# Output projection of a hybrid gMLP and attention layer: eight tile products per block against Strassen's seven, float32 on eight Trainium2 cores

## The edit

The four blocks of a core form two pairs (blocks 0 and 1, blocks 2 and 3). For each pair, `y @ w_out` is a 2 x 2 block product (two token blocks, two halves of k, two halves of the columns) and is made by Strassen's seven products of 128 x 512 by 512 x 512 (tokens x k x columns). The factors on the token side are blocks and sums of blocks, built by VectorE and split per product. The factors on the weight side are quarters of `w_out` and four sums of quarters; the sums are built in DRAM in each core, by four copies of 1 MB from DRAM to DRAM (SyncE's queue) and four accumulating transfers (GpSimd's queue), and then loaded as 1 MB pieces. Each weight factor is split once and used for pair 0 and pair 1 in a row. Products are combined partly by accumulating in a PSUM bank, partly by additions on VectorE (`sum_steps`, `sum_sums`, `sum_y`). The output comes out in the order of blocks 1, 3, 0, 2. The gain's two column halves are scaled with opposite signs. The diff is cut to its core:

```diff
+    w_sums = {j: nc.dram_tensor(f"w_sum_{j}", [KH * P, HALF], F32, kind="Internal") for j in (4, 5, 6, 7)}
...
+        PRODUCTS = [(1, 0), (1, 1), (7, 0), (7, 1), (6, 0), (6, 1), (5, 0), (5, 1), (4, 0), (4, 1), (3, 0), (2, 0),
+                    (3, 1), (2, 1)]
...
+        W_PLACE = {1: 6, 7: 7, 6: 4, 5: 5, 4: 2, 2: 6, 3: 7}
+        w_raw = {j: wo_raw[:, place] for j, place in W_PLACE.items()}
+        w_lo = {j: wo[:, place] for j, place in W_PLACE.items()}
+        w_hi = {1: wo_11_hi, 7: wo_step_hi, 6: wo[:, 0], 5: wo[:, 1], 4: wo[:, 3], 2: wo_11_hi, 3: wo_step_hi}
+        W_ORDER = (1, 7, 6, 5, 4, 2, 3)
...
+        PIECES = [(1, HALF, D, (5, 0)), (3, HALF, D, (5, 1)), (1, 0, HALF, (4, 0)), (3, 0, HALF, (4, 1)),
+                  (0, HALF, D, (3, 0)), (0, 0, HALF, (2, 0)), (2, HALF, D, (3, 1)), (2, 0, HALF // 2, (2, 1)),
+                  (2, HALF // 2, HALF, (2, 1))]
+        FINISHED = PART_ORDER = (1, 3, 0, 2)
+        OUT_CHUNKS = [(t, a, e) for t in FINISHED for u, a, e, _ in PIECES if u == t]
         BESIDE = len(OUT_CHUNKS) - 2
...
+                if (g, i) == (U, PAIRS - 1):
+                    sp.dma_start(w_sums[5].ap(), W_DRAM[1, 1]).then_inc(first_w_copied, 16)
+                    sp.dma_start(w_sums[7].ap(), W_DRAM[2, 2]).then_inc(first_w_copied, 16)
+                if (g, i) == (ZB, PAIRS - 1):
+                    sp.dma_start(w_sums[6].ap(), W_DRAM[2, 2]).then_inc(last_w_copied, 16)
+                    sp.dma_start(w_sums[4].ap(), W_DRAM[2, 1]).then_inc(last_w_copied, 16)
...
+            def load_w(j):
+                if j in w_sums:
+                    sp.wait_ge(w_added[j], 16)
+                    source = w_sums[j].ap().rearrange("(k p) c -> p k c", p=P)
+                else:
+                    source = W_QUARTERS[{1: (1, 1), 2: (2, 1), 3: (2, 2)}[j]]
+                sp.dma_start(w_raw[j], source).then_inc(wo_in[j], 16)
+
+            for i, j in enumerate((1, 7, 6, 5)):
+                sp.wait_ge(w_used, PAIRS * ZB + i + 1)
+                load_w(j)
+            sp.wait_ge(attended, OWN)
+            for t in range(2):
+                sp.dma_start(xs[:, t, :], x_rows[t + 1]).then_inc(xs_in[t], 16)
+            sp.wait_ge(w_used, PAIRS * ZA + 3)
+            load_w(4)
+            sp.wait_ge(multiplied, nth(1, 1) + 1)
+            load_w(2)
+            sp.wait_ge(multiplied, nth(7, 1) + 1)
+            load_w(3)
+            sp.wait_ge(multiplied, nth(6, 1) + 1)
+            for t in range(2, OWN):
+                sp.dma_start(residual(t), x_rows[t + 1]).then_inc((late_in, xs_in[1])[t - 2], 16)
...
+            def add_w(j, source, ready=()):
+
+                pool.wait_ge(first_w_copied if j in (5, 7) else last_w_copied, 32)
+                for other in ready:
+                    pool.wait_ge(w_added[other], 16)
+                pool.dma_start(w_sums[j].ap(), source, accum_op=ALU.add, max_dma_last_dim=8192).then_inc(w_added[j], 16)
...
             mask_probs(0)
+            add_w(5, W_DRAM[1, 2])
+            add_w(7, W_DRAM[1, 2])
             mask_probs(1)
+            add_w(6, w_sums[5].ap(), (5,))
             power_ln()
+            add_w(4, w_sums[6].ap(), (6,))
             mask_probs(2)
             bias_v(0)
...
                 if t < 2:
                     pe.wait_ge(o_read, OWN)
+                elif t == 2:
+                    wait_factor(pe, 2, 0)
+                    wait_summed(pe, 3, 0)
                 else:
-                    pe.wait_ge(yt_lo_set, 2 * (t - 2) + 2)
+                    wait_factor(pe, 4, 0)
+                    wait_summed(pe, 5, 0)
 
                 pe.wait_ge(z_used, t + 1)
-                for k in range(4):
+                for k in range(KH):
                     last = turn(turn_y_banks[t % 2][:, k * P:(k + 1) * P], u_act[:, t, k * P:(k + 1) * P])
                 last.then_inc(y_turned, 1)
...
+            def multiply(j, p, target, columns, first):
+
+
+                for k in range(KH):
+                    if p == 0 and k % 2 == 0:
+                        wait_w_lo(pe, j, k // 2)
+                    for part, w in ((0, 0), (0, 1), (1, 0)):
+                        ins = pe.matmul(target, factor(j, p, part)[:, k, :], (w_hi, w_lo)[w][j][:, k, columns],
+                                        start=first and k == part == w == 0, stop=k == KH - 1 and part == 1,
+                                        skip_group_check=not first)
+                ins.then_inc(multiplied, 1)
+
+            def project_y():
+                whole = slice(0, HALF)
+                for j, p in PRODUCTS:
+                    wait_factor(pe, j, p)
+                    if j == 1:
+                        multiply(j, p, first_banks[p], whole, True)
+                    elif j == 7:
+                        if p == 1:
+                            pe.wait_ge(proj_read, OWN * ZA)
+                        multiply(j, p, step_banks[p], whole, True)
+                    elif j == 6:
+                        if p == 1:
+                            pe.wait_ge(proj_read, OWN * ZA)
+                        multiply(j, p, sum_banks[p], whole, True)
+                    elif j == 5:
+                        pe.wait_ge(sums_summed, p + 1)
+                        multiply(j, p, sum_banks[p], whole, False)
+                    elif j == 4:
+                        pe.wait_ge(steps_summed, p + 1)
+                        multiply(j, p, step_banks[p], whole, False)
+                    elif j == 3:
+                        pe.wait_ge(y_summed, p + 1)
+                        multiply(j, p, sum_banks[p], whole, False)
+                    else:
+                        pe.wait_ge(first_copied, p + 1)
+                        if p == 0:
+                            multiply(j, p, first_banks[p], whole, False)
+                        else:
+                            early, last = slice(0, HALF // 2), slice(HALF // 2, HALF)
+                            pe.wait_ge(y_gained_set, GAIN_ORDER.index(5) + 1)
+                            multiply(j, p, early_bank[:, early], early, True)
+                            multiply(j, p, first_banks[p][:, last], last, False)
+                    if (j, p) == (1, 0):
+                        turn_y(2)
+                        turn_y(3)
...
-            at(116, turn_y, 0)
-            at(123, turn_y, 1)
+            at(117, turn_y, 0)
+            at(117, turn_y, 1)
...
-            turns = {(2 * (t - 1), 1): [lambda t=t: turn_y(t)] for t in range(2, OWN)}
-            for o in range(len(OUT_CHUNKS)):
-                project_y(o, turns)
+            project_y()
...
+            split_w(1)
             gate_silu()
             copy_attention(3)
-            split(WO, 0)
             leave(ZA, 0)
-            split(WO, 1)
-            split(WO, 2)
-            turned_hi(0, 1)
+            factor_hi(1, 0)
+            factor_hi(1, 1)
             leave(ZA, 1)
-            split(WO, 3)
-            turned_hi(0, 0)
-            turned_hi(1, 1)
+            split_w(7)
+            factor_hi(7, 0)
+            factor_hi(7, 1)
+            factor_hi(2, 0)
+            factor_hi(4, 0)
             leave(ZA, 2)
-            split(WO + 1, 0)
-            turned_hi(1, 0)
-            split(WO + 1, 1)
+            factor_hi(5, 0)
+            split_w(6)
+            factor_hi(6, 0)
+            factor_hi(3, 0)
+            split_w(5)
             leave(ZA, 3)
-            split(WO + 1, 2)
-            split(WO + 1, 3)
-            for o, (t, a, e) in enumerate(OUT_CHUNKS):
+            copy_first(0)
+            factor_hi(4, 1)
+            factor_hi(2, 1)
+            factor_hi(5, 1)
+            factor_hi(6, 1)
+            copy_first(1)
+            split_w(4)
+            factor_hi(3, 1)
+            split_w(2)
+            split_w(3)
+            for o in range(len(PIECES)):
                 square_y(o)
...
+            def sum_factor(j, p):
+                a, b = 2 * p, 2 * p + 1
+                wait_place(dve, j, p)
+                target = factor_raw(j, p)
+                if j == 7:
+                    dve.wait_ge(b_gated, b + 1)
+                    ins = dve.tensor_tensor(target, q_t[:, a, :, :], q_t[:, b, :, :], ALU.subtract)
+                elif j == 5:
+                    dve.wait_ge(y_turned, b + 1)
+                    dve.wait_ge(factor_hi_set, HI_ORDER.index((4, p)) + 1)
+                    dve.wait_ge(b_gated, b + 1)
+                    ins = dve.tensor_tensor(target, turned_y(b), q_t[:, b, :, :], ALU.subtract)
+                elif j == 6:
+                    wait_summed(dve, 5, p)
+                    ins = dve.scalar_tensor_tensor(out=target, in0=factor_raw(5, p), scalar=-1.0, in1=q_t[:, a, :, :],
+                                                   op0=ALU.mult, op1=ALU.subtract)
                 else:
-                    source = yb_t[:, t, :, :]
-                dve.tensor_tensor(yt[:, t % 2, 1, 4 * part:4 * part + 4, :], source,
```

(180 more changed lines are left out.)

214 lines of the change are left out of this document (135 added, 79 removed).

## The computation

```python
def hybrid_layer(x, pre_g, w_in, ln_g, ln_b, w_s, b_s, sinks, rel_bias, w_out, post_g):
    h = rms_norm(x, pre_g)                       # x: 1 x 4096 x 1024, float32
    proj = h @ w_in                              # 1024 x 2816
    ...                                          # split into u, v, z, q, k, v, z
    y_a = chunked_spatial_gating(u, vv, ln_g, ln_b, w_s, b_s) * jax.nn.silu(a_z)
    y_b = sliding_window_sink_attention(q, k, v, sinks, rel_bias) * jax.nn.silu(b_z)
    y = jnp.concatenate([y_a, y_b], axis=-1) @ w_out      # 4096 x 1024 @ 1024 x 1024
    return x + rms_norm(y, post_g)
```

## Where the time went without the edit

| what | value |
|---|---|
| timed runs | median 208.58 us, lowest 208.2 us, highest 236.12 us, 3 runs |
| profiled execution, slowest core (core 1) | span 206.9 us; spans of the eight cores 205.0 to 206.9 us |
| PE busy | 198.7 us, 96% of the span |
| DVE (VectorE) / ACT (ScalarE) / POOL (GpSimd) busy | 144.7 / 116.2 / 46.5 us |
| mean granted TensorE clock, per core | 0.992 to 0.996 |
| DMA | 25.78 MB, mean 125 GB/s |
| chain that ended last | PE 93%, DMA 3%, DVE 1% |

### One profiled run, no edit

One profiled execution on the slowest core, in us unless ns is written; L12 is line 12 of the kernel. 1 busy time (PEld: TensorE's weight loads), 2 busy tenths in 40 slices (PEclk: granted clock), 3 DMA queues, 4 the chain that ended last, 5 costly groups with the idle time before them and its releaser, 6 DMA issues.

```text
span 206.9 us, 2749 instructions; the slowest of 8 cores (205.0 to 206.9 us)
## 1 busy us (share of the span) xinstructions
PE 198.7 (96%) x1010; PEld 166.8 (81%) x1010; DVE 144.7 (70%) x250; ACT 116.2 (56%) x218; POOL 46.5 (22%) x44
## 2 busy tenths in 40 slices
PE   7899999999999999999999999999999999999970
PEld 6599888988888878888888888788888788888860
DVE  0678398999988998697599979849624835452423
ACT  4368374738999459935995774395305561411120
POOL 1003000005900900402039926666000000000000
PEclk9999999999999999999999999999999999999996
DMA  5999798296050860000852205891058202323203
GB/s 107 272 286 295 232 306 286 55 276 207 2 105 6 218 182 0 0 3 13 209 183 51 55 2 104 204 235 68 0 78 226 101 3 101 101 101 105 101 0 101
DMA packets 14428, 25.78 MB, mean 125 GB/s; under 512 B 1408, under 2 KB 4544, under 8 KB 14416
## 3 DMA queue, kind: packets, MB, share of 16 engines
q1 hardware_dynamic: 13840, 24.55, 42.9%
q0 software_dynamic: 288, 0.60, 1.7%
q10 hardware_dynamic: 288, 0.46, 0.7%
HBM read 22.99 MB, written 2.62 MB: 124 GB/s over the span
## 4 chain that ended last, share of the span: by engine, by line
PE 93%; DMA 3%; DVE 1%; SPq 0%; issue 0%; ACT 0%; DVEq 0%
PE wide L447 21%; PE proj_a L447 21%; PE proj_b L447 21%; PE wide L511 6%; PE wide L575 4%; PE pv L613 4%; PE pv L514 3%; DMA wq_raw<-in_w_in 3%; PE proj_a L511 2%; PE wide L514 2%; PE wide L491 2%; PE wide L441 2%; PE pv L447 1%; PE pv L441 1%; PE pv L495 1%; PE wide L495 1%
## 5 line engine op out<-in xcount | busy, mean ns | idle before, releaser
L447 PE MATMUL wide<-ring,yt 128*128 128x512 f32 (+1 forms) x216 | 44.7, 367 | 0.0
L447 PEld LDWEIGHTS wide<-ring,yt 128*128 128x128 f32 x216 | 37.2, 189 | 6.8 <-DVE ring L1035 0.3
L447 PE MATMUL proj_b<-ring,xt 128*128 128x512 f32 x144 | 35.6, 394 | 0.0
L1035 DVE TENSOR_TENSOR ring<-ring_raw,ring 128x1024 fp32r<-128x1024 f32 x24 | 29.8, 1260 | 8.1 <-ACT ring L698 7.9
L447 PE MATMUL proj_a<-ring,xt 128*128 128x512 f32 x144 | 35.2, 393 | 0.0
L447 PEld LDWEIGHTS proj_a<-ring,xt 128*128 128x128 f32 x144 | 26.6, 188 | 5.4
L447 PEld LDWEIGHTS proj_b<-ring,xt 128*128 128x128 f32 x144 | 26.5, 188 | 5.3
L698 ACT ACTIVATE ring<-ring_raw 128x1024 fp32r<-128x1024 f32 x24 | 24.4, 1051 | 7.9 <-DMA ring_raw<-in_w_out 7.8
L372 POOL TENSOR_SCALAR_AFFINE_SELECT probs_t<-probs_t 128x512 fp32r<-128x512 f32 x16 | 14.6, 931 | 38.5 <-ACT probs_t L698 35.1
L839 ACT ACTIVATE squares_out<-wide 128x512 f32<-128x512 f32 (+1 forms) x9 | 4.9, 548 | 27.1 <-PE wide L447 27.1
L511 PE MATMUL wide<-xt,wq 128*128 128x512 f32 x54 | 15.3, 392 | 0.0
(11 more groups left out here) (155 smaller groups left out, 338.9 us busy)
## 6 DMA issues: line engine op xcount, KB each, us to landing
ring_raw<-in_w_in SPq DMA_DIRECT2D x16, 512.0 KB, 7.2
ring_raw<-in_w_out SPq DMA_DIRECT2D x8, 512.0 KB, 6.4
wq_raw<-in_w_in SPq DMA_DIRECT2D x6, 384.0 KB, 11.7
xt_raw<-in_x_turned SPq DMA_DIRECT2D x7, 320.0 KB, 9.0
xs<-in_x_rows SPq DMA_DIRECT2D x4, 512.0 KB, 5.4
out<-xs SPq DMA_DIRECT2D x7, 256.0 KB, 2.7
wq_raw<-in_w_in SPq DMA_DIRECT2D x6, 128.0 KB, 6.3
ws_raw<-in_w_spatial SPq DMA_DIRECT2D x1, 512.0 KB, 15.2
```

The source lines that it names most:

```text
L447: ins = pe.matmul(target, stationary(part), moving(w), start=(first and part == 0 and w == 0), stop=(last and part == 1))
L1035: dve.tensor_tensor(ring_part(ring, g, i, 1), ring_part(ring_raw, g, i, 1), ring_part(ring, g, i, 0).bitcast(F32), ALU.subtract).then_inc( ...
```

## Forecast, written ahead of the run

The prediction took PE to bound the output projection: 208.6 - 5.5 (fewer matmuls) + 1.5 (stall before block 3) + 0.6 (tail) = 205.2 us, 80% range 202.6 to 209.0 us.

## On the chip

The edit cost 10.2% of the run time.

The changed kernel takes 229.5 us (median of 4 runs, 228.66 to 230.24), the kernel before 208.39 us beside it (median of 4). The ratio is 1.1022, 95% interval 1.0983 to 1.106: slower by 10%. One of the four runs of the kernel before, at 236.12 us, was in a slower state and is not in the ratio. The experiments further down ran on three chips on which TensorE was granted 0.81 of full speed through the middle of the kernel (0.85 on average, where the two kernels above show 0.99 and 0.95). The kernel before takes 229.04, 228.94 and 229.16 us on them, so each experiment is compared with the kernel before on its own chip and not with the times above; where two edited kernels from different chips are set side by side, the text says so.

What follows compares the result with a forecast made beforehand.

Steps and rivals of the forecast that it cites:

- products taken from PE: Output projection on PE: Strassen's seven products need 168 full matmuls instead of 192, 5.5 us off the path.
- wait of PE before block 3 is turned: After the first product, PE ready at 158.3 us waits for the last block's z, gate near 159.5; 1.5 us allowed.
- tail after PE's last matmul: At the end, an addition and one more piece of 256 columns make the tail 0.6 us longer.
- the outside case: DRAM copies and serial accumulations hold GpSimd's queue and the weights some 8 us: 213 us; slower by over 2%, chance 0.12.
- PE bounds the output projection: From 155.48 to 200.42 us the chain is PE alone: 216 output-projection matmuls plus two groups of transposes.
- 24 fewer matmuls: Output projection: 168 full matmuls instead of 192, at 0.230 us each, take 5.5 us off the path.
- most of the added work of ACT and DVE fits beside PE: Output projection: added splits and factors put DVE close to PE's pace, a product pair in 5.5 us; one place doesn't fit.

## Review

### Why the prediction was wrong

The main cause of the measured loss: GpSimd's queue is worked in order, and the change put two transfers that wait for DRAM sums into it ahead of the layer norm's power and the masks of attention. The first wait took 27.3 us; the power ran 18.7 us late, PE stood for 18 us in all at 100 to 150 us, and the output projection began 21.6 us late. On chips with a lower granted clock (0.85), where the kernel before takes 228.9 to 229.2 us, the changed kernel took 242.75 us, and 227.9 and 227.73 us with those two transfers moved down the queue and all else kept. With the sums alone added to the kernel before, it went from 229.04 to 242.08 us on one chip. At that clock the traffic as such cost nothing (228.3 us with all transfers in the kernel before and no blocking); near full clock that isn't settled.

The steps of the prediction, against the profiled execution of the changed kernel (span 227.1 us, before 206.9 us; the largest term is a delay read off as a whole, with the low clock after the stall in it):

| term | predicted | measured |
|---|---|---|
| products taken from PE | -5.5 us | -5.4 us (44.1 to 38.7 us) |
| wait of PE before block 3 is turned | +1.5 us | +0.6 us |
| wait of the last product for its PSUM bank | not in the sum | +1.8 us |
| tail after PE's last matmul | +0.6 us | +1.5 us |
| later start of the output projection (blocking by the DRAM sums) | no term | +21.6 us |
| sum | -3.4 us | +20.1 us (spans: +20.2) |

- The step that failed is the sum without a term for the DRAM sums. The prediction did describe the mechanism, copies and serial accumulations that hold GpSimd's queue ahead of the power and the weights, but as the outside case, "for some 8 us" and 213 us, with a chance of 0.12 for slower. It was the case that came, and more than twice as large. The kernel before showed what was needed to see it: POOL reached the power at 95.9 us after 7.8 us of waiting for DVE, so that was all the slack. In the changed kernel the last copy was issued at 71.9 us and had 24 us to land before the power was due, behind two accumulations. It took 41.9 us. About 7 us of the wait were not even needed: the third accumulation waits for the copy of sum 4 only because it shares a semaphore with the copy of sum 6.
- That PE bounds the output projection, and what 24 fewer matmuls bring, was right: 12 matmuls of 512 columns take 2.73 us, 0.227 each, and the products sum to 38.7 us.
- That most of the added work of ACT and DVE fits beside PE was right: PE waited for them only at the turning of block 3 (0.6 us) and before the last of the fourteen products. The first of these was smaller than forecast, since the last z came at 179.34 us, just before PE had done the first product.
- The tail was mis-sized, in a place where the prediction counted only additions. DVE is busy for 39.1 of the last 50.0 us, where it was 22.8 of 51.4, and finishes the four blocks in order, each with a round over ACT (sum, square, root, scale). The product before the last was done by 214.4 us, its sum on DVE came at 217.7. So 1.8 us of wait on PE and 1.5 us of tail eat 3.3 of the 5.4 us.
- Without blocking, with the third and fourth accumulation late, the change was worth 0.4 to 0.5% at clock 0.85 (ratios 0.9954 and 0.9959 on two chips). With no sums made at all, single cores at clock 0.99 were 1.5 us faster than the kernel before on the same chip (203.9 against 205.4). That the kernel with its sums keeps this gain at full clock is not shown: in the execution in which two of its cores came nearest to it, at clock 0.984, they took 208.9 and 209.3 us.

The Trainium skill, "TensorE: Matmul & The Clock Gate", section "Architectural detail: the array is 16× 32×32, not 1× 128×128", says of the engines' queues that "GPSIMD is per-Q7 strict FIFO". By that rule the two waits hold the power whatever data they concern, and the trace agrees: 27.3 us of wait, and the power behind it.

### What to carry to other kernels

Before a transfer with a wait goes into an engine's queue, find what stands behind it there and when that is due; issue it at the first place where nothing behind it is urgent, or where its condition is surely met. A transfer that feeds nothing for 60 us can still cost 20 us through the queue it waits in. And price a transfer by its landing beside the other transfers of all eight cores, not by what one of its size took in a quiet stretch.

When an algorithm takes work from the bounding engine and gives it to the others, look at its end as a chain of its own: here the seven products took 5.4 us from PE, and in-order finishing on DVE took back 3.3.

### What the runs showed of the hardware

- Accumulating transfers from DRAM to DRAM are slow in company. Issued at 71 us by all eight cores, with copies beside them, the slower of the first two took 44.6 us to land 1 MB, and the DMA engines were busy 0.92 to 1.02 of the time from 70 to 110 us while moving 127 to 195 GB/s; the window from 150 to 160 us, with loads into SBUF alone, goes far above (295 GB/s at 0.97). GpSimd's queue, by the page of the profile, moves 4.79 MB for 17.6% of the 16 engines' span, SyncE's 31.89 MB for 49.7%: 3.7% per MB against 1.6%. With plain transfers in their place it is 10.8% for the same 4.79 MB.
- The Trainium skill, "Collectives: The Full Stack", section "The bandwidth ceiling: the fold count and why AG ≠ RS ≠ AR", says in its account of ReduceScatter that the add in the DMA engines needs two source reads, where a copy needs one. The drop from 17.6 to 10.8% when the add is left out agrees in direction; by which part of the path it comes no run here separates.
- A small DVE instruction with two inputs from SBUF can be held for as long as POOL works without a gap: in the changed kernel one of 8 columns took 10.3 us, over four POOL instructions in a row, and on six of the eight cores such an instruction took 10.3 to 11.9 us. It isn't always so. In the kernel before the same four POOL instructions ran in a row and DVE's longest took 2.33 us; with the traffic added and not blocking, two took 2.30 us each, one after the other, during two POOL instructions in a row, so DVE was served between them. With the accumulations late it took 0.17 us, as POOL's split began only after it. What decides whether DVE gets a turn is not shown. The Trainium skill, "SBUF — State Buffer", section "Who interferes with whom", calls the port pair that the two engines share an exclusive lock and says that a DVE instruction with two SBUF inputs contends with a GpSimd instruction that reads SBUF. The trace agrees, and shows that the wait can span four POOL instructions.
- The same blocking costs less at a lower granted clock. With the sums alone added to the kernel before, cores granted 0.85 took 233.3 to 240.3 us, where they took 225.0 to 227.3 without; two cores granted 0.95 took 225.5 and 228.9 us, where cores at 0.99 took 204.6 to 206.3 without. The more time the bounding engine needs for itself, the more of a delay elsewhere it hides.
- The lower clock doesn't take a whole die. In one execution of the changed kernel without the sums, cores 0 and 1 were granted 0.989 and 0.991 and took 203.6 and 204.0 us, while cores 2 and 3 of the same die were granted 0.860 and 0.854 and took 223.5 and 224.4 us.
